# RMSNorms behind the MLPs: the squares of the eight channel blocks are added on VectorE in fp32, and TensorE sums over the channels once per segment

## The diff under test

It concerns the norms behind the MLPs, that is (b, ni) with ni = 2, 4, 6 for both halves and ni = 8 for b = 0; the last norm of b = 1, the first norms and those behind the mixers stay as they are. ScalarE writes the squares in fp32: block 0 into the tile `rs` of the segment, the others into the three tiles `gat`. VectorE adds block after block, and writes the last sum in bf16 into a tile `sq`. TensorE does one matmul with `onesM` per segment in place of eight. Over the program that is 18 segments, 14 of them 512 columns wide and 4 of 128 columns.

```diff
--- before.py
+++ after.py
@@ -304,6 +304,10 @@
     def last(b):
         return SEGS[b][-1]
 
+    def added(b, ni):
+
+        return ni and ni % 2 == 0 and (b, ni) != (1, 2 * DEPTH)
+
     def half_done(b, l):
 
         if (b, l) == (0, 0):
@@ -328,12 +332,13 @@
 
         def square_sum(b, ni, seg, k, bank):
             o, n = span(seg)
-            if k == 0:
+            alone = bool(added(b, ni))
+            if k == 0 or alone:
                 t, free = ps.take("st", b, ni, seg, among=(bank,))
                 wait(free)
             t = ps.tiles[bank]
-            pe.wait_ge(*at("sq", b, ni, seg, k))
-            pe.matmul(t[:, 0:n], onesM[:, :], sqs.use("sq", b, ni, seg, k)[:, 0:n], start=(k == 0),
+            pe.wait_ge(*at("sqt" if alone else "sq", b, ni, seg, k))
+            pe.matmul(t[:, 0:n], onesM[:, :], sqs.use("sq", b, ni, seg, k)[:, 0:n], start=(k == 0 or alone),
                       stop=(k == KC - 1)).then_inc(*inc("sqd", b, ni, seg, k))
 
         def pay(left):
@@ -553,7 +558,7 @@
                             pe.wait_ge(*at("f", b, l, 16 * a + 15, seg))
                         for oc in range(2):
                             product(("f2", b, l, a, 2 * g + oc, seg), wt, oc, fbuf[b], o, n, nk=16)
-                            if a == 1:
+                            if a == 1 and (2 * g + oc == KC - 1 or not added(b, 2 * l + 2)):
                                 owed.append((b, 2 * l + 2, seg, 2 * g + oc, 5 + seg))
                     given_back.append(("f2", b, l, a, g))
                     if with_ada and a == 0:
@@ -616,6 +621,20 @@
             wait(free)
             act.activation(out=t[:, 0:n], in_=xT[:, k, c0:c0 + n], func=AF.Square).then_inc(
                 *inc("sq", b, ni, seg, k))
+
+        def square_for_sum(b, ni, seg, k):
+            c0, n = cols(b, seg)
+            if k == 0:
+                t, free = rsr.take("acc", b, ni, seg, among=(seg,))
+            else:
+                t, free = gat.take("sqf", b, ni, seg, k)
+            wait(free)
+            if k == KC - 1:
+                _, free = sqs.take("sq", b, ni, seg, k)
+                sqs.use("sq", b, ni, seg, k, free=("sqd", b, ni, seg, k))
+                wait(free)
+            act.activation(out=t[:, 0:n], in_=xT[:, k, c0:c0 + n], func=AF.Square).then_inc(
+                *inc("sqf", b, ni, seg, k))
 
         def root(b, ni, seg):
             o, n = span(seg)
@@ -790,7 +809,10 @@
                         for seg in SEGS[b]:
                             for oc in range(2):
                                 act.wait_ge(*at("x", b, 2 * l + 2, seg, 2 * g + oc))
-                                square(b, 2 * l + 2, seg, 2 * g + oc)
+                                if added(b, 2 * l + 2):
+                                    square_for_sum(b, 2 * l + 2, seg, 2 * g + oc)
+                                else:
+                                    square(b, 2 * l + 2, seg, 2 * g + oc)
                                 tick()
             finish(norms)
             norms.append(norm(b, 2 * l + 2))
@@ -918,6 +940,24 @@
                 dve.wait_ge(*at("rt", *done))
                 dve.tensor_tensor(out=xT[:, k, c0:c0 + n], in0=xT[:, k, c0:c0 + n], in1=u[:, 0:n],
                                   op=ALU.add).then_inc(*inc(*done))
+
+        def add_square(b, ni, seg, k):
+            o, n = span(seg)
+            dve.wait_ge(*at("sqf", b, ni, seg, k))
+            if k == 0:
+                return
+            acc = rsr.use("acc", b, ni, seg, free=("sqt", b, ni, seg, KC - 1))
+            if k > 1:
+                dve.wait_ge(*at("sqa", b, ni, seg, k - 1))
+            if k < KC - 1:
+                s = gat.use("sqf", b, ni, seg, k, free=("sqa", b, ni, seg, k))
+                dve.tensor_tensor(out=acc[:, 0:n], in0=acc[:, 0:n], in1=s[:, 0:n], op=ALU.add).then_inc(
+                    *inc("sqa", b, ni, seg, k))
+            else:
+                s = gat.use("sqf", b, ni, seg, k, free=("sqt", b, ni, seg, k))
+                u = sqs_t[sqs.index("sq", b, ni, seg, k)]
+                dve.tensor_tensor(out=u[:, 0:n], in0=acc[:, 0:n], in1=s[:, 0:n], op=ALU.add).then_inc(
+                    *inc("sqt", b, ni, seg, k))
 
         def out_residual(b, l):
             for g in range(2):
@@ -1220,15 +1260,22 @@
                             tick()
                     if with_ada:
                         ada(l + 1, 8 * a + g)
+                late = None
                 for g in range(4):
                     for seg in SEGS[b]:
                         for oc in range(2):
                             k = 2 * g + oc
                             residual(b, l, 2 * l + 2, 5, seg, k, ("f2", b, l, a, k, seg), half=(a == 0))
+                            if late:
+                                add_square(*late)
+                            if a == 1 and added(b, 2 * l + 2):
+                                late = (b, 2 * l + 2, seg, k)
                             if a == 1:
                                 tick()
                     if with_ada and a == 0:
                         ada(l + 1, 4 + g)
+                if late:
+                    add_square(*late)
                 if a == 0 and l % 2 == 0 and b == 1:
                     prepare_bias(l // 2)
             finish(norms)
```

## The program it belongs to

```python
def rmsnorm(x, g):
    xf = x.astype(jnp.float32)
    y = xf * lax.rsqrt(jnp.mean(xf * xf, axis=-1, keepdims=True) + EPS)
    return (y * g.astype(jnp.float32)).astype(x.dtype)

def trunk(x, c, ...):
    for l in range(DEPTH):                       # DEPTH = 4, D_MODEL = 1024, D_FF = 4096
        h = modulate(rmsnorm(x, norm_g[l, 0]), sh1, sc1)
        y = even_mixer(h, ...) if l % 2 == 0 else odd_mixer(h, ...)
        x = x + g1[:, None, :] * y
        h = modulate(rmsnorm(x, norm_g[l, 1]), sh2, sc2)
        x = x + g2[:, None, :] * (jnp.square(jax.nn.relu(h @ w_ff1[l])) @ w_ff2[l])
    x = rmsnorm(x, final_g)
    return x, ...
```

## The kernel as it stood

| | |
|---|---|
| median of 3 executions | 3174.73 us (3171.84 to 3426.72) |
| the profiled execution, its own time | 3168.01 us |
| its span, slowest core (the fastest) | 3166.5 us (3150.1 us) |
| TensorE matmul busy | 2903.5 us, 92% |
| VectorE busy | 1406.8 us, 44% |
| ScalarE busy | 1027.1 us, 32% |
| GpSimd busy | 230.9 us, 7% |
| DMA engines | 43.2% in the weights' queue |
| chain that ended last | PE 78%, DVE 6%, DMA 6%, issue 5%, ACT 3% |
| all sums for RMSNorms on TensorE (line 336) | 360 matmuls |

### Its profile

The page is one execution under the profiler, slowest core; times in us unless marked ns, Lnnn a source line. Parts: engine busy times, 40 slices in busy tenths (PEclk is TensorE's granted clock), DMA queues, the critical chain, the costliest instruction groups (busy, mean ns, idle before and its releaser), DMA issues.

```text
span 3166.5 us, 49439 instructions; the slowest of 8 cores (3150.1 to 3166.5 us)
## 1 busy us (share of the span) xinstructions
PE 2903.5 (92%) x17586; PEld 1423.2 (45%) x17906; DVE 1406.8 (44%) x2498; ACT 1027.1 (32%) x1774; POOL 230.9 (7%) x407
## 2 busy tenths in 40 slices
PE   1678799999998999999998989999999899999997
PEld 1334345554444445554443434555444444555443
DVE  2255563334337663325324556332532756332533
ACT  1435351223224441223234345122322444222221
POOL 1100010000001110000001010000000110000000
PEclk9889899999999999999998999999999999999999
DMA  8655456744333346644444354664444224333542
GB/s 164 155 108 99 90 96 130 134 81 79 70 78 61 72 90 128 126 86 75 80 77 106 66 109 94 126 124 86 79 80 80 53 57 86 72 69 63 131 80 80
DMA packets 65638, 294.49 MB, mean 93 GB/s; under 512 B 7540, under 2 KB 22900, under 8 KB 36216
## 3 DMA queue, kind: packets, MB, share of 16 engines
q0 software_dynamic: 38304, 252.25, 43.2%
q1 hardware_dynamic: 27096, 39.06, 4.3%
HBM read 498.34 MB, written 13.24 MB: 162 GB/s over the span
## 4 chain that ended last, share of the span: by engine, by line
PE 78%; DVE 6%; DMA 6%; issue 5%; ACT 3%; SPq 1%; POOL 1%; DVEq 0%; ACTq 0%; POOLq 0%
PE ps L351 72%; DMA stk<-a 2%; PE ps L336 2%; PE ps L404 2%; DMA xT<-x_d 2%; DVE tmp L878 2%; DMA ring<-w_d 1%; SPq L1264 1%; PE ps L368 1%; ACT h L643 1%; DVE stat L1150 1%; DVE tmp L1187 1%; ACT vraw L766 1%; PE ps L499 0%; ACT gat L687 0%
## 5 line engine op out<-in xcount | busy, mean ns | idle before, releaser
L351 PE MATMUL ps<-h,ring 128*128 128x512 bf16 (+1 forms) x7197 | 1392.3, 350 | 106.8 <-DMA ring<-w_d 36.3
L351 PEld LDWEIGHTS ps<-h,ring 128*128 128x128 bf16 x7360 | 660.0, 99 | 800.5 <-issue 141.2
L351 PE MATMUL ps<-fbuf,ring 128*128 128x512 bf16 (+1 forms) x5020 | 953.7, 346 | 5.5
L687 ACT ACTIVATE gat<-ps 128x512 f32<-128x512 f32 (+1 forms) x720 | 376.6, 530 | 1030.5 <-PE ps L351 1007.0
L351 PEld LDWEIGHTS ps<-fbuf,ring 128*128 128x128 bf16 x5120 | 459.5, 98 | 483.7
L908 DVE SCALAR_TENSOR_TENSOR xT<-ps,mods,xT 128x512 f32<-128x512 f32 x384 | 287.8, 751 | 830.7 <-PE ps L351 811.5
L1218 DVE TENSOR_TENSOR fbuf<-gat 128x512 bf16<-128x512 f32 (+1 forms) x640 | 394.8, 627 | 464.0 <-ACT gat L687 456.7
L617 ACT ACTIVATE sq<-xT 128x512 bf16<-128x512 f32 (+1 forms) x360 | 199.7, 564 | 641.8 <-DVE xT L908 538.2
L1297 POOL DMA_DIRECT2D ring<-w_d x228 | 123.7, 543 | 2510.0 <-PE ps L351 2385.2
L351 PE MATMUL ps<-mo,ring 128*128 128x512 bf16 (+1 forms) x1257 | 252.4, 346 | 11.3 <-DVE tmp L915 3.7
L643 ACT ACTIVATE h<-tmp,mods 128x512 bf16<-128x512 f32 x256 | 182.2, 718 | 140.6 <-DVE tmp L878 138.6
(11 more groups left out here) (95 smaller groups left out, 1062.1 us busy)
## 6 DMA issues: line engine op xcount, KB each, us to landing
ring<-w_d POOLq DMA_DIRECT2D x228, 1024.0 KB, 8.5
xT<-x_d SPq DMA_DIRECT2D x4, 2048.0 KB, 13.6
y_d<-xT SPq DMA_DIRECT2D x8, 1024.0 KB, 4.7
stk<-a SPq DMA_DIRECT2D x48, 135.0 KB, 5.2
stk<-a POOLq DMA_DIRECT2D x48, 135.0 KB, 4.7
stk<-a SPq DMA_DIRECT2D x16, 134.0 KB, 7.0
stk<-a POOLq DMA_DIRECT2D x16, 134.0 KB, 5.3
lng<-lvg_d SPq DMA_DIRECT2D x4, 512.0 KB, 4.1
```

What stands on the lines that cost most here:

```text
L351: mm = pe.matmul(t[:, 0:n], wt[:, tile * nk + k, :], src[:, k, c0:c0 + n], start=(k == 0), stop=(k == nk - 1))
L687: act.activation(out=t[:, 0:n], in_=bank[:, 0:n], func=func).then_inc(*inc(name, *key))
```

## Forecast, written ahead of the run

TensorE was taken to bound the second f2 pass; removed summing matmuls give 20.9 + 1.8 = 22.7 us, adds cost nothing, 1 us is taken off for a wait: 3174.7 - 21.7 = 3153 us, range 3141 to 3165 us.

## Measured

Change in run time: -0.81%.

| | before | after |
|---|---|---|
| median of the comparison's runs | 3196.02 us (7 runs) | 3146.99 us (7 runs) |
| lowest | 3171.46 us | 3144.01 us |
| the profiled execution, its own time | 3168.01 us | 3146.99 us |
| its span: slowest core, mean of the eight | 3166.5, 3157.7 us | 3145.4, 3136.6 us |

The ratio of the new time to the old is 0.9919, 95% interval 0.9900 to 0.9938. 0.81% of 3171.8 us (the middle one of the three times of before that are left) is 25.7 us, with 19.7 to 31.7 us inside the interval (the medians of what is left, 3171.84 and 3145.95 us, differ by 25.9 us). The forecast was 3153 us, a gain of 21.7 us.

A forecast was written before the change was run, and what follows sets the result against it.

The forecast's parts named there:

- The start at 3174.7 us: Whole kernel before the change: the time from which the forecast subtracted its gain of 21.7 us to reach 3153 us.
- 1 us taken off the gain for a wait where layer 2's mixer begins with narrow products: Start of layer 2's mixer: the summing matmul can wait about 1 us for the last add, so 1 us less gain.
- All in a stream without gaps, so all of it should come off the end: Second f2 passes: the 22.7 us of removed summing matmuls should shorten the kernel by their full time.
- TensorE is the bound and issues without gaps in the second `f2` passes: Second f2 pass: TensorE issues a matmul every 0.213 us at full granted clock and is never idle.
- the sum of 22.7 us: TensorE time freed by removed summing matmuls: 98 wide ones give 20.9 us, 28 narrow ones 1.8 us.
- its two prices: TensorE time claimed for each removed summing matmul: 0.213 us for a wide one, 0.066 us for a narrow one.
- 76 us of adds cost nothing: Second f2 passes: VectorE's added fp32 adds, 98 x 0.69 + 28 x 0.29 = 76 us, fit into its idle time.
- No wait at the first mixer behind it: Norm's tail: last sum near 927.5, summing matmuls issued only at 929.26, so no wait; the 3.31 us stall stays.
- the term for the slots: Second f2 passes: the gain from the summing matmuls' freed TensorE time, 22.7 us together.
- The rival: Adds in VectorE's queue ahead of PSUM-freeing work hold TensorE up, ending at 3228 us; slower by over 2% given 0.02.

## Afterwards

### Why the prediction's mechanism was right, and which of its steps failed

The main cause of the outcome: the norms behind the MLPs no longer take seven of eight summing matmuls from TensorE, which is the bound in the second `f2` pass of each MLP, and nearly every freed slot there comes off the end. With 98 wide and 28 narrow matmuls gone the time fell to 0.9919 of the old one (0.9900 to 0.9938). With as many matmuls put back on TensorE and all of VectorE's adds kept, it was 0.9999 (0.9984 to 1.0014), and the second `f2` pass of b = 0 with the MLP pass behind it took 176.6 us as before the change (173.2 us with it): the gain is those slots.

The forecast was a gain of 21.7 us, to 3153 us; the comparison says a gain of 25.7 us (19.7 to 31.7), and the changed kernel's mean was 3146.9 us in six runs, 6.1 us below the forecast. Three steps failed.

- **The start at 3174.7 us: failed, 3.4 us too high.** It was the median of three executions, of which one took 3426.72 us, so it was the higher of the other two. Fourteen later executions of the kernel before had a mean of 3171.3 us. This part of the error has to do with the starting value and not with the change.
- **1 us taken off the gain for a wait where layer 2's mixer begins with narrow products: failed.** The wait is there and is larger, 1.59 us, but it costs nothing. With every add done twice the wait was 2.56 us and the stall behind it shrank from 3.54 to 2.57 us, 5.13 us together in both, and TensorE went on at the same point, 9.20 and 9.19 us behind the last `f2` work; with no adds at all it was 9.14 us, and 9.15 us before the change. ScalarE's chain of table loads, Ln and Exp sets that restart.
- **"All in a stream without gaps, so all of it should come off the end": failed at that same boundary.** Three of the 14 slots freed in the half b = 1 of layer 1 lay behind the last `f2` load, ahead of the stall for ScalarE. From the start of the `f2` pass to the restart it was 66.77 us before and 64.45 us after: 2.32 of 3.02 us came off. That 0.7 us is lost without any add too (64.40 us), so it is not the price of the wait; by luck it is nearly the 1 us that was taken off. Into layer 1's mixer 2.71 of 3.02 us were measured and into layer 3's 3.00 us; kernels with the same matmuls differ by 0.37 us at the first of these points (97.95 to 98.32 us), so no loss is shown there.

What held:

- **TensorE is the bound and issues without gaps in the second `f2` passes.** The pass over 1152 columns went from 65.6 to 62.4 us on every core, and a further 0.22 us came off the start of the next pass. The unchanged last pass stayed at 57.4 us.
- **What the slots are worth: the sum of 22.7 us held, its two prices were off in opposite ways.** The forecast took 0.213 us for a wide matmul (from a count of records in 10 us, a coarse count) and 0.066 us for a narrow one (the busy time of 128 of them, which run into their neighbours' overlap). Passes without sums give both: 256 wide `f1` matmuls take 55.25 us, 0.2158 us each; the like pass with 128 narrow ones in addition takes 62.40 us, so 0.0559 us each. 98 x 0.2158 + 28 x 0.0559 = 22.7 us again. For b = 0 that makes 14 x 0.2158 + 7 x 0.0559 = 3.41 us a layer, and 3.42 us were measured.
- **76 us of adds cost nothing.** Each add stands behind a residual in the 2.7 us that VectorE has idle until the next product (3.45 less 0.75 us), and still leaves 2.10 us. With every add done twice the ratio was 0.9927, with none 0.9923, with one 0.9919; the intervals are about 0.25% to either side for the first two and 0.2% for the last. The `f2` pass of b = 0 was 62.4 us in all three. VectorE's busy time grew by 62 us and not by 76, as an add starts before the residual ahead of it has ended (at 903.84 us, when the residual from 903.18 us lasts until 903.93).
- **No wait at the first mixer behind it.** The last add ends 1.17 us before TensorE asks for it, and the stall of 3.31 us is 3.25 us now. ScalarE's Ln and Exp brought no gain beyond that, as was said.

How large the gain is: the stages sum to 22.0 us. Over all runs the mean of the eight cores' spans fell from 3159.0 us (14 runs) to 3136.6 us (6 runs), 22.4 us, and was 3138.2 and 3136.7 us with doubled adds and with none. The slowest core, which the metric takes, fell from 3171.3 to 3146.9 us, 24.4 us. The 25.7 us of the comparison rest on three executions of the kernel before, whose mean was 3172.7 us. So the term for the slots was not undersized by 4 us. Why the slowest core gained 2 us more than the mean of the eight stays open; the cores differ by several us in the even layers' mixers, and that spread was not taken apart.

The rival, that each add would hold TensorE up for its whole length and end 53 us slower, is ruled out by the kernel with doubled adds: the second adds, another 75.0 us of VectorE's instructions, left the pass at 62.4 us.

### What to carry to other kernels

Where one engine has no gap in a stage, price a change there by the distance of its instructions, taken from a long pass without idle time (its length divided by the count), and not from their durations or from the count in a short window: a matmul of 0.379 us duration was worth 0.216 us. Work moved to an engine that waits each time for the bound one is free as long as it fits in that wait (here 0.68 of 2.7 us; twice as much fitted too, but cost 0.45 us at the end of each pass of b = 0, where the next stage asks for the sum). A wait can cost nothing where another engine's chain sets the restart: waits of 1.59 and 2.56 us both ended in the same restart. Slots freed ahead of such a stall bring little: 2.32 of 3.02 us here. And a starting value taken as the median of three executions can be off by as much as such a change gives at its edges, here 3.4 us.

### What the runs showed of the hardware

TensorE's matmuls came every 0.2158 us (512 columns) and every 0.0559 us (128 columns), each with its own weight load, at a granted clock of 1.00, on all eight cores at once. The Trainium skill, in "TensorE: Matmul & The Clock Gate", section "Back-to-back issue gap", has N / 2.4 + 2.5 ns for the gap of an isolated matmul at full clock; an estimate by it is 215.8 and 55.8 ns, and the traces agree with both. The same section says that a real stream of weight loads and matmuls runs at about 131 ns (N = 512) and 81 ns (N = 128) each; the stream here does neither, and the measurement decides.

VectorE's fp32 add of 128x512 took 0.683 us, and where it followed another instruction at once it started 0.09 us before that one's end. The Trainium skill, in "VectorE: DVE Perf Modes", section "The TRN2 errata — SBUF-src ops pay a fixed extra latency per instruction", gives (N + 151) / 0.96 ns, 691 ns, for such an add; the trace agrees within about 1%.

The eight cores agree to 0.1 us through most MLP passes (single cores were up to 1.2 us longer in a first pass) and differ by several us in the mixers of the even layers, where TensorE stalls: layer 2's mixer of b = 0 took 167.8 to 173.4 us by core before the change and 169.0 to 173.0 us after it. The granted clock after a stall differs at one and the same point of the program. Here is the stretch behind the stall at layer 1's mixer, of one core of the kernel before and one of the kernel after, each from about 0.14 us behind the restart:

```profile
936.00:942.00 6.00, 5.15 (x24) 2.00 (x22) 4.93 (x22) 0.21 (x1) 0.80 (x2) 1.00 0.00 0
```

```profile
934.00:940.00 6.00, 6.00 (x16) 2.17 (x15) 4.93 (x22) 0.19 (x1) 0.80 (x2) 0.55 0.00 0
```

The first had a clock of 1.00, 2.4 GHz, and 24 matmuls; the second a mean of 0.55, so mostly 1.2 GHz, and 16. Yet layer 1's mixer of b = 0 took 125.2 to 125.3 us on every core after, this one among them, and 125.3 to 125.5 us before: later stalls took the difference up. This is why time by stage, over all cores, tells more of a change of under 1% than one core's span.
